# A hybrid DeltaNet and pooling block on eight cores: GpSimd's 128x1024 operations as four pieces of 128x256

## The diff under test

`make_slab_lo` and the multiplication of the decays by the masked beta are each issued as `PIECES` = 4 instructions of 128x256 over successive columns instead of one of 128x1024. The semaphore (`slab_lo_done`, `gamb_done`) is raised by the last piece alone, so who waits for what is the same. VectorE's three low parts and GpSimd's 22 of the FFN are not touched.

```diff
+PIECES = 4
...
+        def piece(n):
+            return slice(n * SEQ // PIECES, (n + 1) * SEQ // PIECES)
...
                 if m >= 2:

                     pool_.wait_ge(S["dense_done"], last_use(SPLIT_SLABS[m - 2]))
-                pool_.tensor_tensor(slab_lo[:, m % 2, :], stage[:, SPLIT_SLABS[m] % 2, :],
-                                    slab_hi[:, m % 2, :].bitcast(F32), ALU.subtract)\
-                    .then_inc(S["slab_lo_done"], 1)
+
+                for n in range(PIECES):
+                    c = piece(n)
+                    last = pool_.tensor_tensor(slab_lo[:, m % 2, c], stage[:, SPLIT_SLABS[m] % 2, c],
+                                               slab_hi[:, m % 2, c].bitcast(F32), ALU.subtract)
+                last.then_inc(S["slab_lo_done"], 1)
...
                 pool_.wait_ge(S["gam_exp"], 2 * (h + 1))
                 pool_.wait_ge(S["beta_m_done"], 2 * (h + 1))
-                pool_.tensor_tensor(gam[:, :], gam[:, :], beta_m[:, :], ALU.mult).then_inc(S["gamb_done"], 1)
+                for n in range(PIECES):
+                    c = piece(n)
+                    last = pool_.tensor_tensor(gam[:, c], gam[:, c], beta_m[:, c], ALU.mult)
+                last.then_inc(S["gamb_done"], 1)
```

## The computation

```python
h = rmsnorm(x, norm1_w); proj = h @ w_in
o_a = gated_deltanet(q, k, v, z, b, a)      # 4 heads of 128; causal conv of 4 taps, silu, l2norm
o_b = multiscale_pool(proj[..., c_a:])      # 4 groups, trailing windows 2, 4, 8, 16
x = x + concat([o_a, o_b]) @ w_out
h = rmsnorm(x, norm2_w)
gate, val = split(causal_dwconv(h @ w_up, ffn_conv_w) + ffn_conv_b)   # 3 taps
x = x + (silu(gate) * val) @ w_down         # d_ff 2816
return rmsnorm(x, final_norm_w)
# inside gated_deltanet, per head and chunk of tokens:
G = cumsum(g); gamma = exp(where(incl, G_i - G_j, -inf))
A = where(strict, (k k^T) * beta * gamma, 0) + I
u, w = solve(A, [v * beta, k * beta * exp(G)])
# then a scan over the chunks: v_new = u - w S; o = q exp(G) S + (q k^T * gamma) v_new; S = S exp(G_last) + k_d^T v_new
```

## The kernel as it stood

| | |
|---|---|
| median of 3 runs | 469.59 us (451.34, 469.59, 500.43) |
| profiled execution | 451.67 us |
| its span on the slowest core (core 7) | 449.9 us |
| spans of the 8 cores | 440.4 to 449.9 us |
| mean granted TensorE clock | 0.965 to 0.982 |
| TensorE matmuls busy | 389.7 us (87%) |
| VectorE busy | 281.0 us (62%) |
| ScalarE busy | 180.8 us (40%) |
| GpSimd busy | 135.9 us (30%), 124 instructions |

### One profiled run, no edit

One profiled execution on the slowest core, in us unless ns is written; L12 is line 12 of the kernel. 1 busy time (PEld: TensorE's weight loads), 2 busy tenths in 40 slices (PEclk: granted clock), 3 DMA queues, 4 the chain that ended last, 5 costly groups with the idle time before them and its releaser, 6 DMA issues.

```text
span 449.9 us, 6863 instructions; the slowest of 8 cores (440.4 to 449.9 us)
## 1 busy us (share of the span) xinstructions
PE 389.7 (87%) x2610; PEld 346.0 (77%) x2610; DVE 281.0 (62%) x586; ACT 180.8 (40%) x309; POOL 135.9 (30%) x124
## 2 busy tenths in 40 slices
PE   0889997898798995989969978897889999999993
PEld 0548676777787874888759978786889999999991
DVE  5898996867857865966786756642244343434343
ACT  2863473054431450520634214330155445444543
POOL 7022643802308004430020015100025544554450
PEclk9999998999899996999997999997999999999998
DMA  7822001007300021000012311119959999999301
GB/s 202 284 117 95 0 1 47 2 0 241 134 1 0 1 93 47 1 1 1 1 47 86 102 49 49 47 45 323 329 193 325 316 308 328 324 320 333 134 1 47
DMA packets 13024, 55.99 MB, mean 124 GB/s; under 512 B 1728, under 2 KB 3008, under 8 KB 9920
## 3 DMA queue, kind: packets, MB, share of 16 engines
q1 hardware_dynamic: 12704, 55.40, 37.1%
q10 hardware_dynamic: 288, 0.16, 0.2%
HBM read 55.03 MB, written 0.52 MB: 123 GB/s over the span
## 4 chain that ended last, share of the span: by engine, by line
PE 61%; DVE 21%; issue 7%; DMA 5%; ACT 4%; POOL 1%; SPq 0%; DVEq 0%; ACTq 0%; POOLq 0%
PE ps L1632 18%; PE ps L1331 13%; PE ps L1539 3%; PE ps L1447 3%; PE ps L1273 3%; PE ps L1548 3%; DVE kv L367 3%; DMA big<-in_xT 2%; DVE inv L1132 2%; DVE rstd_row L891 2%; PE ps L1231 2%; DMA big<-in_w_out 2%; PE ps L1233 2%; PE ps L1232 2%; DVE inv_lhs L1050 2%
## 5 line engine op out<-in xcount | busy, mean ns | idle before, releaser
L1632 PEld LDWEIGHTS ps<-kv,ring 128*128 128x128 f32 x704 | 82.1, 190 | 2.6 <-issue 0.8
L572 POOL TENSOR_TENSOR slab_lo<-ring,slab_hi 128x1024 fp32r<-128x1024 f32 x22 | 52.1, 2367 | 103.3 <-ACT slab_hi L804 103.3
L1632 PE MATMUL ps<-kv,ring 128*128 128x130 f32 x704 | 82.4, 275 | 0.6 <-DVE kv L1183 0.6
L1196 DVE SCALAR_TENSOR_TENSOR raw<-ps,cols,raw 128x128 f32<-128x128 f32 x88 | 30.9, 351 | 54.4 <-ACT raw L814 52.8
L726 ACT ACTIVATE t<-ps 128x256 f32<-128x256 f32 x48 | 18.3, 386 | 90.1 <-PE ps L1539 90.1
L1331 PE MATMUL ps<-xw_hi,slab_hi 128*128 128x512 f32 (+1 forms) x120 | 49.0, 409 | 0.0
L1331 PE MATMUL ps<-xw_lo,slab_hi 128*128 128x512 f32 (+1 forms) x120 | 47.9, 399 | 0.0
L1331 PE MATMUL ps<-xw_hi,slab_lo 128*128 128x512 f32 (+1 forms) x120 | 47.4, 395 | 0.0
L466 POOL TENSOR_TENSOR slab_lo<-stage,slab_hi 128x1024 fp32r<-128x1024 f32 x6 | 14.2, 2368 | 70.8 <-ACT slab_hi L588 70.8
L814 ACT ACTIVATE raw<-ps,cols 128x128 f32<-128x128 f32 x44 | 20.2, 460 | 34.4 <-PE ps L1632 34.4
L367 DVE SCALAR_TENSOR_TENSOR kv<-raw,cols,kv 128x1023 f32<-128x1023 f32 (+2 forms) x24 | 33.8, 1408 | 0.4
(11 more groups left out here) (274 smaller groups left out, 784.8 us busy)
## 6 DMA issues: line engine op xcount, KB each, us to landing
ring<-in_w_up SPq DMA_DIRECT2D x22, 1024.0 KB, 7.7
ring<-in_w_down SPq DMA_DIRECT2D x22, 512.0 KB, 8.7
stage<-in_w_in SPq DMA_DIRECT2D x20, 512.0 KB, 3.6
big<-in_xT SPq DMA_DIRECT2D x8, 512.0 KB, 12.8
big<-in_w_out SPq DMA_DIRECT2D x1, 2560.0 KB, 13.2
big<-in_w_out SPq DMA_DIRECT2D x1, 1536.0 KB, 9.9
xwn<-in_xT SPq DMA_DIRECT2D x1, 520.0 KB, 3.8
inv_rhs<-in_final_norm_w SPq DMA_DIRECT2D x1, 512.0 KB, 10.8
```

Of the source, the lines that this page charges most:

```text
L572: pool_.tensor_tensor(down_lo[:, g % 2, :], ring_down(g), down_hi[:, g % 2, :].bitcast(F32), ALU.subtract)\
L1196: dve.scalar_tensor_tensor(y, bank(up_bank(g, e))[:, LEAD - tap:WIN - tap], cols[:, c + LEAD - tap:c + LEAD - tap + 1], y, ALU.mult, ALU.add)\
L1632: last = pe.matmul(bank(up_bank(g, e))[:, 0:WIN], ring_up(g)[:, e, k, :], h2[:, k, :], start=(k == 0), stop=(k == KT - 1))
```

## Measured

Change in run time: -2.6%.

The changed kernel takes 438.7 us (median of 4 runs, 437.17 to 459.02). Against the kernel before it is at a ratio of 0.9736, 95% interval 0.9675 to 0.9796: 2.6% faster, 11.8 us, where 9.2 us (a ratio of 0.980) had been forecast. The ratio compares only runs in which no half of the chip ran at a lowered clock: 437.17, 439.77 and 437.63 us against 451.34 and 448.58, without the 459.02 of the changed kernel and the 469.59 and 500.43 of the kernel before. The profiled execution took 437.17 us, 14.5 us less than the 451.67 of before. Its slowest core is core 4, with a span of 435.1 us; on the eight cores the FFN starts 10.3 to 15.9 us earlier.

What follows compares the result with a forecast made beforehand. TensorE holds 61% of the chain and VectorE 21%; GpSimd instructions shut VectorE out, leaving TensorE idle. 2.1 + 1.7 + 3.2 + 1.2 + 1.0 (clock) = 9.2 us, so 451.7 becomes 442.5, range 438.5 to 448.5.

Steps and rivals of the forecast that it cites:

- part 1: First head's decays and low part: VectorE gets through between pieces and releases TensorE earlier; worth 2.1 us, bounds 1.5 to 2.9.
- part 2: Second head's preparation: TensorE goes on 3.2 us earlier, partly lost to alternating taps and pieces; 1.7 us, bounds 1.0 to 3.2.
- part 3: Third head's preparation: new values earlier, TensorE at 171.0 against 174.16, all kept; 3.2 us, bounds 2.8 to 3.3.
- part 4: Fourth head's preparation, decays alone: TensorE gets new values at 234.35 against 235.58; 1.2 us, bounds 0.8 to 1.7.
- No gain: Low parts of slabs 3, 6 and 9 taken at nothing; shifted decay sides plus or minus 0.3 us.
- A piece: One 128x256 GpSimd instruction: 0.67 us, four lasting 2.56 against 2.36 whole, 0.2 us more for each one replaced.
- clock term: TensorE's clock after its idle times in third and fourth heads falls less; 1.0 us, bounds 0 to 3.5.
- A: Rival: VectorE operations meet new GpSimd waits, other parts lose half, clock gives nothing; 4 to 5 us left, 447; chance 0.16.
- B: Rival: shared ports not given over between pieces, VectorE waits for four as for one; 452.5 us; chance 0.09.
- C: Rival: pieces are dear, over about 1.1 us each, making decays late; 460 us at 1.5 us a piece; chance 0.03.

Runs made afterwards that it cites:

- before_taps: The kernel before, no GpSimd instruction changed, with VectorE's first two q taps moved behind the new values; ratio 0.9799 to the kernel before.
- before_warm: The kernel before plus 14 and 6 never-read TensorE products in the idle time ahead of the third and fourth heads' new values; ratio 0.9960.
- after_taps: The changed kernel with VectorE's first two q taps moved behind the new values; ratio 0.9728 to the kernel before.
- after_fill: The changed kernel with dense TensorE products from behind the scan's new-value product moved ahead of it, into idle time; ratio 0.9713 to the kernel before.
- after_again: The changed kernel unaltered, measured again in the third group; 455.63 us against 466.94 for the kernel before, ratio 0.9757.
- ffn_pieces: The changed kernel with the FFN's 22 low parts also cut into four pieces each; ratio 0.9753 to the kernel before.
- low_only: The changed kernel with only the low parts cut into four pieces, decays left whole; ratio 0.9822 to the kernel before.
- decays_only: The changed kernel with only the decays cut into four pieces, low parts left whole; ratio 0.9803 to the kernel before.
- two_pieces: The changed kernel with PIECES set to 2, pieces of 128x512; ratio 0.9829 to the kernel before.
- eight_pieces: The changed kernel with PIECES set to 8, pieces of 128x128; ratio 0.9689 to the kernel before.
- mix: The changed kernel with low parts in eight pieces, decays in four, q taps moved behind new values for third and fourth heads only; ratio 0.9709.
- mix_fill: mix with 4 and 6 portions of projection products put into TensorE's remaining idle time before the new values; 452.5 us, ratio 0.9686.

## Afterwards

### Why the prediction held, and where it was off

**The mechanism** held: VectorE shut out for one whole GpSimd instruction, the pair given over at each boundary. Two, four and eight pieces show it as a series, each half alone shows it at its own place, and before_taps shows the other side of it, the gain without a cut.

**The forecast** was 442.5 us from a profiled 451.67. The profiled execution after took 437.17, just under the range's lower end, and the median of the runs, 438.7, just inside it. By its terms:

```
term                   predicted   measured  (stretches, median of 8 cores)
part 1                    2.1        1.95
part 2                    1.7        1.76, some 0.2 of it the clock
part 3 and its clock      3.2 + 0.5  4.1
part 4 and its clock      1.2 + 0.5  1.9
"No gain" (2 and 4)       0 +/- 0.3  2.0 in 2; 0.7 in 4
sum                       9.2       12.4
```

The clock's 1.0 us is shared evenly between parts 3 and 4 in this table. The measured sum is 1.95 + 1.76 + 4.1 + 1.9 + 2.0 + 0.7; the timed runs give 11.8 us, the two profiled executions, with a different slowest core each, 14.5.

Waits and clock can be told apart, since in each stretch the clock stayed at 1.00 on some cores, with the change and without. The lengths of the stretches on those cores alone (us; uncut in stretch 2: before, before_warm and before_taps; in the others: before_warm, which has the GpSimd instructions of before, and whose filling products end before the new values come; changed: the changed kernel, median):

```
                        1      2      3      4      5      7
uncut, at 1.00          -    33.4   9.25  49.24  12.50  11.00
changed, at 1.00        -    33.2   7.70  49.65   9.44   9.70
waits, measured       1.95    0.2   1.55   -0.4   3.06   1.30
waits, predicted      2.1      0    1.7      0    3.2    1.2
```

In stretch 1 all cores gained alike. So the waits are worth 7.7 us where 8.2 had been said, and the clock the rest: some 4 of the 11.8 us, where 1.0 had been said.

**A piece** was put at 0.67 us and took 0.73, by a slope from 145 to 1024 elements drawn across two kinds of operation. It made little difference: each wait is one piece, and 0.06 us apiece is lost in the sum; the multiplication beside the low part took 0.77 us where 0.3 to 0.75 had been named. Four take 2.85 us where 2.56 was said, 0.5 us more than whole and not 0.2. GpSimd had the room for it.

**Part 1** has the mask product at 66.11 instead of the 65.35 that I gave, but this core also begins its decays 0.65 us later, so 0.1 us of it is real. **Part 2** came as worked out, alternation included (taps of 1.7 us each). **Part 3**: through at 0.80 and 1.55 us, TensorE's wait down to 2.41 as forecast (2.5). **Part 4**: 2.52, forecast 2.5.

**The clock term was mis-sized**, and this is the step that failed. It had 1.0 us, and only for parts 3 and 4. It was worth some 4 us, past its own bound of 3.5. Shown for parts 3 and 4: before_warm alone is worth 1.1 and 1.3 us; with idle times of 0.94 and 1.1 us (after_taps) or 0.56 and 1.0 (after_fill) the clock is 1.00 on eight cores of eight, and with 5.63 and 3.77 (before) on none. The changed kernel lies between. At 2.4 to 2.5 us of idle time it stays at 1.00 on two cores in part 3 and on three in part 4 (5 and 4 of eight in after_again), where I had written that no row settles how deep it falls: it goes by core. The third head's window of core 4, with the fall in it, and the fourth's, without:

```profile
167.00:170.00 3.00, 2.28 (x8) 1.85 (x9) 1.01 (x3) 0.00 (x0) 3.00 (x5) 0.72 0.13 34
...
226.00:229.00 3.00, 1.70 (x13) 1.70 (x14) 1.73 (x5) 0.00 (x0) 2.26 (x4) 1.00 0.00 0
```

In part 2 the prediction had no clock term at all, though the idle time in front of it, 3.49 us, is about that of part 4; the fall there cost some 0.2 us in stretch 3 and 1.1 in stretch 4, as shown above.

The larger miss is in stretch 2, which the prediction had under "No gain": it looked there for waits and found none, and did not look at the clock. Behind the first product of the first head's solve TensorE's clock was lowered on seven cores of eight before. The windows of core 7, before and then after:

```profile
73.00:77.00 4.00, 3.37 (x17) 3.16 (x17) 2.12 (x6) 1.76 (x4) 0.00 (x0) 0.57 0.37 131
```

```profile
72.00:77.00 5.00, 4.64 (x31) 4.23 (x32) 3.04 (x8) 2.33 (x4) 0.46 (x1) 1.00 0.31 107
```

Stretch 2 goes by this in all kernels with at most four pieces. In kernels without a cut it is 33.4 or 33.5 us long on cores with 1.00 in its first four microseconds, and 34.8 to 36.6 on the others. In the runs of the changed kernel it is 33.1 to 34.1 us on the former and 35.0 to 35.7 on the latter. Core 4, the only one that fell in both profiles, gained 0.0; core 5, which fell in neither, 0.2; the others 1.8 to 3.3. It is chance on each core and the change shifts the chance: 1.00 on 5 of 24 core profiles of kernels without a cut (before, before_warm, before_taps), on 20 of 24 of the changed one (the profiles of the changed kernel, of after_again and of ffn_pieces, the same code up to there). But after_taps, the same up to there as well, fell on five of eight; with it and after_fill it is 29 of 40.

The likely reason is the shorter idle time ahead of it in part 1, where VectorE's three waits became shorter. TensorE's idle times of 0.4 us or more between the decays and that first product add up as follows, against the core profiles with a clock of 1.00 behind them:

```
                                      idle (us)   at 1.00
uncut                                   3.8        5 of 24
low_only                                3.0        4 of 8
decays_only                             2.7        2 of 8
two_pieces                              2.5        4 of 8
four pieces                             2.0       29 of 40
eight_pieces                            1.4        8 of 8
mix, mix_fill                           1.0       16 of 16
```

That the clock makes the 2 us is shown, and that on the whole it stays up more often where the idle time is shorter. These kernels differ in VectorE's and GpSimd's work as well, and no run filled that idle time by itself, so that the idle time is the cause is argued.

**Rivals.** A (waits re-form, 447) is what part 2 does, and stretch 4 with 0.4 us; the others kept theirs. B is refuted. C was right in its mechanism, which decides at a longer queue and not at a dearer piece: it shows at eight pieces, in stretch 3, for 1.2 us. The chance of "same", 0.49, and of "faster", 0.48, were even, since 2% lay in the middle of my case; with the clock of stretch 2 in the sum it would not have.

**The range** left little room on the side of the gain: 3.5 us was written down as the bound of the clock, but the lower end, 438.5, lies only 4.0 us from the forecast, and the other terms' bounds share it. With a clock term four times too small, that the median of the runs lies inside the range, by 0.2 us, is luck.

### What to carry to other kernels

Look in the timeline for VectorE instructions that take several times what their form takes elsewhere and that end just behind a GpSimd instruction: each of them is shut out for one GpSimd instruction, so cut that one into pieces until a piece is about as long as the VectorE work beside it, and stop where the last piece makes someone late. Before cutting, see whether the shut-out instruction stands in front of an operand of TensorE that reads PSUM and could go first; that edit of one table was worth some four fifths of the same gain. And when idle time of TensorE is shortened, add up what its clock cost behind *every* such gap, not only behind the longest, and count by cores, since a gap of middling length lowers it on some and not on others.

### What the runs showed of the hardware

- A GpSimd instruction with two fp32 inputs of 128 partitions takes 2.36, 1.28, 0.73 and 0.46 us for 1024, 512, 256 and 128 elements. Between the ends that is 2.12 ns an element and 0.19 us fixed; by these two, 512 and 256 come out as 1.27 and 0.73.
- TensorE's clock behind idle times of about 2.4 us stayed at 1.00 on some cores and fell on others in one and the same execution; behind 1.1 us or less (after_taps) it stayed on all, behind 1.7 to 1.9 us on 13 cores of 16 (parts 3 and 4 of eight_pieces), behind 3.49 it fell on 12 cores of 16 (part 2 of before and before_warm), behind 3.77 and 5.63 (before) on all.
- With eight pieces stretch 2 is 34.9 us long on most cores at a clock of 1.00, 1.8 us longer than with four at the same clock: the whole decay sides behind the third low part come later and meet VectorE's tap of 128x1024 (1.49 us beside 0.75) and an operand product (1.17 beside 0.59).
- A VectorE instruction that reads PSUM and one SBUF tile (`v_new`, 128x128) took 0.34 us beside a whole 2.38 us GpSimd instruction.
